# Twelve down projections as seven products of halves, in a two-layer streaming encoder on eight cores

**Profile.** How to read it: one execution, slowest core, us unless ns; L and a number is a source line. 1 busy time by engine, 2 the same in 40 slices (tenths; PEclk the granted TensorE clock), 3 DMA queues, 4 the chain that set the end, 5 groups by cost and what they waited for, 6 DMA issues and landing times.

```text
span 2637.2 us, 38044 instructions; the slowest of 8 cores (2627.9 to 2637.2 us)
## 1 busy us (share of the span) xinstructions
PE 2567.2 (97%) x13030; PEld 1229.1 (47%) x13030; DVE 1587.9 (60%) x2382; ACT 684.2 (26%) x1179; POOL 337.0 (13%) x548
## 2 busy tenths in 40 slices
PE   6999989899999999999999999999999999999998
PEld 3585534344444444444444444444444444444443
DVE  5523977745478463784638736487356855379722
ACT  4522114222142221322222222322113222131221
POOL 3101012111111011101111100200101001010100
PEclk9999999999999999999999999999999999999999
DMA  9899997996478764844546554564647646463442
GB/s 209 177 205 190 233 214 177 205 216 217 150 214 223 199 221 155 253 171 152 205 168 223 180 180 167 177 224 173 193 170 198 201 159 217 152 207 127 140 184 102
DMA packets 151724, 496.17 MB, mean 188 GB/s; under 512 B 85200, under 2 KB 85584, under 8 KB 108400
## 3 DMA queue, kind: packets, MB, share of 16 engines
q1 hardware_dynamic: 136848, 406.90, 45.8%
q0 software_dynamic: 14688, 86.83, 18.6%
HBM read 482.98 MB, written 63.96 MB: 207 GB/s over the span
## 4 chain that ended last, share of the span: by engine, by line
PE 90%; DMA 6%; DVE 1%; issue 1%; POOL 1%; ACT 0%; SPq 0%; DVEq 0%; POOLq 0%; ACTq 0%
PE ps L452 55%; PE ps L616 20%; PE ps L460 12%; DMA sb_wr<-w_units 3%; DMA kept<-sb_wr 3%; PE ps L642 1%; PE ps L444 1%; DMA kept<-sb_h 1%; DVE sb_h L1120 0%; PE ps L504 0%; DMA sb_h<-x 0%; PE ps L488 0%; POOL sb_rsd L1404 0%; PE ps L466 0%; DVE sb_Fall L1239 0%
## 5 line engine op out<-in xcount | busy, mean ns | idle before, releaser
L452 PE MATMUL ps<-sb_hA,sb_wr 128*128 128x512 bf16 (+1 forms) x4160 | 834.8, 362 | 0.8 <-DVE sb_h L1120 0.8
L452 PE MATMUL ps<-sb_hB,sb_wr 128*128 128x512 bf16 (+1 forms) x3200 | 692.2, 378 | 12.6 <-DMA sb_wr<-w_units 8.8
L1170 DVE SCALAR_TENSOR_TENSOR sb_acc<-sb_hc,sb_cw,sb_acc 128x512 f32<-128x512 bf16 x960 | 671.8, 756 | 0.0
L452 PEld LDWEIGHTS ps<-sb_hA,sb_wr 128*128 128x128 bf16 x4160 | 406.3, 98 | 420.0 <-issue 2.7
L616 PE MATMUL ps<-sb_wr,sb_actT 128*128 128x512 bf16 x2612 | 572.2, 380 | 3.4 <-DVE sb_h L1120 3.4
L452 PEld LDWEIGHTS ps<-sb_hB,sb_wr 128*128 128x128 bf16 x3200 | 311.4, 98 | 384.9 <-issue 19.0
L1133 DVE TENSOR_TENSOR sb_actT<-ps,sb_Fall 128x512 bf16<-128x512 f32 (+2 forms) x376 | 247.5, 659 | 342.0 <-PE ps L452 326.6
L888 ACT ACTIVATE sb_Fall<-ps 128x512 f32<-128x512 f32 (+2 forms) x376 | 214.3, 572 | 879.1 <-PE ps L452 665.6
L1120 DVE TENSOR_TENSOR sb_h<-ps,sb_h 128x512 f32<-128x512 f32 x256 | 163.8, 686 | 415.7 <-PE ps L616 342.9
L616 PEld LDWEIGHTS ps<-sb_wr,sb_actT 128*128 128x128 bf16 x2612 | 254.2, 98 | 310.5 <-issue 9.2
L802 ACT ACTIVATE sb_hnt<-sb_h 128x1024 bf16<-128x1024 f32 x161 | 169.0, 1052 | 343.2 <-DVE sb_h L1120 335.2
(11 more groups left out here) (119 smaller groups left out, 1125.0 us busy)
## 6 DMA issues: line engine op xcount, KB each, us to landing
sb_wr<-kept SPq DMA_DIRECT2D x240, 1024.0 KB, 6.0
sb_wr<-w_units POOLq DMA_DIRECT2D x53, 1024.0 KB, 16.3
sb_wr<-kept SPq DMA_DIRECT2D x52, 896.0 KB, 4.7
kept<-sb_wr SPq DMA_DIRECT2D x36, 1024.0 KB, 16.3
sb_g<-grow SPq DMA_DIRECT2D x38, 512.0 KB, 9.6
sb_h<-x SPq DMA_DIRECT2D x33, 512.0 KB, 11.9
out<-sb_h POOLq DMA_DIRECT2D x28, 512.0 KB, 3.5
sb_wr<-w_units POOLq DMA_DIRECT2D x10, 896.0 KB, 13.5
```

Of the source, the lines that this page charges most:

```text
L452: i = e.matmul(p[:, 0:n], view[:, k, oc * 128:(oc + 1) * 128], src[:, k, seg[0]:seg[1]], start=k == 0, stop=k == KC - 1)
L1170: e.scalar_tensor_tensor(out=acc[:, c, :], in0=src, scalar=col, in1=acc[:, c, :], op0=ALU.mult, op1=ALU.add).then_inc(*S.tap.up((t, c, j)))
```

**Timings so far.**

- time, median of 3 runs: 2638.82 us (2638.42 to 2650.28)
- span of the profiled execution, slowest core: 2637.2 us (cores 2627.9 to 2637.2)
- granted TensorE clock, mean of each core: 0.994 to 0.996
- busy: PE, DVE, ACT, POOL: 2567.2, 1587.9, 684.2, 337.0 us
- chain that ended last: PE 90%, DMA 6%, DVE 1%
- mean DMA rate: 188 GB/s
- convolution taps on DVE (L1170): 960, 756 ns each

**Computes.**

```python
# layer 0
z = rmsnorm(h, g0) @ even_w_in                       # 1024 -> 1536
h = h + concat(mixer_a(gelu(z[:1024])), mixer_b(z[1024:])) @ even_w_out
h = h + swiglu(rmsnorm(h, f0), wg[0], wu[0], wd[0])
# layer 1
z = rmsnorm(h, g1) @ odd_w_in                        # 1024 -> 2560
h = h + concat(mixer_c(z[:1024]), mixer_d(z[1024:])) @ odd_w_out
h = h + swiglu(rmsnorm(h, f1), wg[1], wu[1], wd[1])
return rmsnorm(h, final_g)

def swiglu(h, wg, wu, wd):                           # wd: 2816 x 1024
    return (silu(h @ wg) * (h @ wu)) @ wd
```

**Change tried.** Let A be a tile's activations (512 rows by 2816) and B the down weights (2816 by 1024), each cut into four quarters: A by rows and by inner index, B by inner index and by output columns. For tiles two to seven, in both layers, the output is gathered from seven products of quarters or sums of quarters in place of eight: `a11 b11`, `a12 b21`, `s2 t2`, `s3 t3`, `s1 t1`, `a22 t4`, `s4 b22`, each 22 products of 128x512. VectorE forms the four sums of activations (`act_sum`, 128 x 2816 elements each, bf16) at each projection, between its additions to `sb_h`; products that share a bank go on gathering in it, with another product between them (`n` is the product's number, `g` the block of 128 rows in a half; banks `sa` for n = 0, 2, 4, 6, `sb` for 1, `sf` for 3 and 5). The four sums of weights (`t1` to `t4`) are made once for each layer from the bf16 copies: during the layer-0 up projections of tile 2 (layer 0's weights) and of tile 3 (layer 1's), six further units pass through the ring, each with four quarters of two inner blocks (the sixth of one); VectorE subtracts them in place, and ScalarE's queue stores the results to DRAM. A down projection streams 77 blocks of 128x512 in 11 units, where it streamed 44 in 6. The taps are finished by step 16 or 20 of the up projections, the LayerNorm's steps are put between the additions, and rows two and three of a tile come first in the norms behind a down projection.

```diff
...
+KH = FC // 2
+PRODUCTS = ("a11", "a12", "s2", "s3", "s1", "a22", "s4")
+STREAM = {"b11": 0, "b21": KH, "t2": 2 * KH, "t3": 3 * KH, "t1": 4 * KH, "t4": 5 * KH, "b12": 6 * KH, "b22": 7 * KH}
+ST_PARTS = ((0, 8), (8, 16), (16, 23), (23, 30), (30, 37), (37, 44), (44, 52), (52, 59), (59, 66), (66, 72), (72, 77))
+QUAD = ("b11", "b21", "b12", "b22")
 H = "halo"
+CONV_END = (16, 20)
+QUAD_SUM = {4: 0, 8: 2, 12: 4, 16: 6, 20: 8, 21: 10}
+QUAD_STORE = {5: 0, 9: 2, 13: 4, 17: 6, 21: 8}
...
+def seven(lead, t):
+
+    return t >= 2
+
+
+def border(t, gi):
+
+    return (2, 3, 0, 1) if gi in (2, 4) and seven(gi // 4, t) else tuple(range(NB))
...
+    def up(lead, js, quads=None):
         out = []
         for j in js:
             out += [("kn", "gate", lead, j * 512, 512), ("kn", "up", lead, j * 512, 512)] if j < 5 else [("gu", lead)]
+            out += [("quad", quads, 2 * j, min(2 * j + 2, KH))] if quads is not None else []
         return out
 
-    def down(lead, half):
+    def down(lead, t, half):
+        if seven(lead, t):
+            return [("st", lead, a, b) for a, b in ST_PARTS if (a >= 4 * KH) == half]
         return [("down", lead, half, a, b) for a, b in KPARTS]
...
+def quads_in(lead, t):
+
+    return {(0, 2): 0, (0, 3): 1}.get((lead, t))
...
+    def entries(lead, name, k, n):
+        return st_d[lead].ap()[:, (STREAM[name] + k) * 512:(STREAM[name] + k + n) * 512]
+
+    def home(u):
+
+        if u[0] == "st":
+            shift = KH if u[2] >= 6 * KH else 0
+            return st_d[u[1]].ap()[:, (u[2] + shift) * 512:(u[3] + shift) * 512]
+        if u[0] == "down":
+            return entries(u[1], "b12" if u[2] else "b11", u[3], u[4] - u[3])
...
+        if gi in (2, 4) and seven(gi // 4, t):
+            return S.resid, ("st", gi // 4, t, 6 if b < 2 else 5, b % 2)
         return S.resid, (("o0", t, b, 1), ("dn", 0, t, 1, b), ("o1", t, b, 1), ("dn", 1, t, 1, b))[gi - 1]
+
+    def half_act(i, j):
+        return actT[:, i * KH:(i + 1) * KH, 32 + j * 256:288 + j * 256]
+
+    def s1_of(lead):
+        flat = hB[:].rearrange("p k t -> p (k t)")[:, 4096 - KH * 256:4096] if lead else \
+            mixE[:].rearrange("p k t -> p (k t)")[:, 0:KH * 256]
+        return flat.rearrange("p (k t) -> p k t", t=256)
...
+                if quads_in(lead, t) is not None:
+                    quad(quads_in(lead, t), 2 * j)
...
+        def ffn_down_seven(lead, t):
+            parts, opened = ST_PARTS, []
+            ps, mine = {}, []
+            for n, name in enumerate(PRODUCTS):
+                if n in (0, 1, 3):
+                    for g in range(2):
+                        group = {0: "sa", 1: "sb", 3: "sf"}[n], lead, t, g
+                        ps[n, g] = take(group)
+                        if n != 1:
+                            mine.append(bank_of[group])
+                            held.add(bank_of[group])
+                for g in range(2):
+                    if n in (2, 4, 5, 6):
+                        w.wait_ge(S.resid, ("st", lead, t, {2: 0, 4: 2, 5: 3, 6: 4}[n], g))
+                        ps[n, g] = ps[3 if n == 5 else 0, g]
+                if name[0] == "s":
+                    w.wait_ge(S.ssum, (lead, t, name))
+                for gs in ((0, 1),) if n < 6 else ((0,), (1,)):
+                    for k in range(KH):
+                        at_entry = n * KH + k
+                        j = next(j for j, (a, b) in enumerate(parts) if a <= at_entry < b)
+                        if j == len(opened):
+                            opened.append(use())
+                        pos, (view,) = opened[j]
+                        w.wait_ge(*loaded(pos))
+                        if n < 2:
+                            w.wait_ge(*made(lead, t, n * KH + k))
+                        for g in gs:
+                            rows_ = actT[:, k + (KH if name in ("a12", "a22", "s4") else 0),
+                                         cols(g + (2 if name in ("s3", "a22") else 0))]
+                            if name == "s1":
+                                rows_ = s1_of(lead)[:, k, g * 128:(g + 1) * 128]
+                            i = e.matmul(ps[n, g][:], rows_, view[:, at_entry - parts[j][0], :],
+                                         start=n in (0, 1, 3) and k == 0, stop=k == KH - 1, skip_group_check=n not in (0, 1, 3))
+                            if k == KH - 1:
+                                i.then_inc(*S.ps.up(("st", lead, t, n, g)))
+                        if n < 6 and at_entry + 1 == parts[j][1]:
+                            if k == KH - 1:
+                                release(S.ps, ("st", lead, t, n, 1))
+                            else:
+                                i.then_inc(*S.wread.up(pos))
+                                release(S.wread, pos)
+                if n == 6:
+                    release(S.ps, ("st", lead, t, n, 1), sum(b > n * KH for a, b in parts))
+                yield n
+            held.difference_update(mine)
+
+        def quad(lead, k):
+            pos, _ = use()
+            release(S.tsum, (pos, "t4"))
...
+                if seven(0, i + 1):
+                    for n in ffn_down_seven(0, i + 1):
+                        if n == 0:
+                            ln_sums(i)
...
+                if seven(1, i):
+                    for n in ffn_down_seven(1, i):
+                        if n == 0:
+                            pooling()
+                        if n == 3:
+                            two = [use(), use()]
+                            for b in out_even(i + 2, two):
+                                pass
+                            release(S.ps, ("o0", i + 2, NB - 1, 1), 2)
+                        if not by_dma(nt, i + 2, 1):
+                            for b in {4: (0, 1), 5: (2, 3)}.get(n, ()):
+                                tr(i + 2, 1, b)
...
+        def quad_store(lead, k):
+            pos = quad_pos[lead, k]
+            view = unit_views(pos)[0]
+            for q, name in enumerate(("t1", "t4", "t3", "t2")):
+                w.wait_ge(S.tsum, (pos, name))
+            for q, name in enumerate(("t1", "t4", "t3", "t2")):
+                n = units[pos][3] - k
+                e.dma_start(out=entries(lead, name, k, n), in_=view[:, q, :, :].rearrange("p k n -> p (k n)")).then_inc(
+                    *S.qkeep[slots[pos]].up((pos, name) if q < 3 else pos))
...
+                    if quads is not None and fc in QUAD_STORE:
+                        quad_store(quads, QUAD_STORE[fc])
+                    if i and fc == CONV_END[i == 1]:
+                        ln_squares(i)
+                if quads is not None:
+                    quad_store(quads, KH - 1)
...
+        def quad_sums(lead, k):
+            pos = quad_pos[lead, k]
+            b11, b21, b12, b22 = (unit_views(pos)[0][:, q, :, :].rearrange("p k n -> p (k n)") for q in range(4))
+            w.wait_ge(S.load[slots[pos]], pos)
+            e.tensor_tensor(out=b11, in0=b12, in1=b11, op=ALU.subtract).then_inc(*S.tsum.up((pos, "t1")))
+            w.wait_ge(S.tsum, (pos, "t1"))
+            e.tensor_tensor(out=b12, in0=b22, in1=b12, op=ALU.subtract).then_inc(*S.tsum.up((pos, "t3")))
+            w.wait_ge(S.tsum, (pos, "t3"))
+            e.tensor_tensor(out=b22, in0=b22, in1=b11, op=ALU.subtract).then_inc(*S.tsum.up((pos, "t2")))
+            w.wait_ge(S.tsum, (pos, "t2"))
+            e.tensor_tensor(out=b21, in0=b21, in1=b22, op=ALU.subtract).then_inc(*S.tsum.up((pos, "t4")))
+
+        def act_sum(lead, t, name):
+            a11, a12, a21, a22, s1 = half_act(0, 0), half_act(1, 0), half_act(0, 1), half_act(1, 1), s1_of(lead)
+            if name == "s1":
+                w.wait_ge(*(S.act, (lead, t, FC - 1, esegs(t)[-1] if lead == 0 else (0, T))))
+                i = e.tensor_tensor(out=s1, in0=a21, in1=a22, op=ALU.add)
+            elif name == "s3":
+                w.wait_ge(S.ssum, (lead, t, "s1"))
+                i = e.tensor_tensor(out=a21, in0=a11, in1=a21, op=ALU.subtract)
+            elif name == "s2":
+                w.wait_ge(S.ssum, (lead, t, "s3"))
+                w.wait_ge(S.ps, ("st", lead, t, 0, 1))
+                i = e.tensor_tensor(out=a11, in0=s1, in1=a11, op=ALU.subtract)
+            else:
+                w.wait_ge(S.ssum, (lead, t, "s2"))
+                w.wait_ge(S.ps, ("st", lead, t, 1, 1))
+                i = e.tensor_tensor(out=a12, in0=a12, in1=a11, op=ALU.subtract)
+            i.then_inc(*S.ssum.up((lead, t, name)))
+
+        def add_product(lead, t, n, g):
+            group = ("sa", "sb", "sa", "sf", "sa", "sf", "sa")[n], lead, t, g
+            b, half = ((g, 0), (g, 0), (g + 2, 0), (g + 2, 1), (g + 2, 1), (g + 2, 0), (g, 1))[n]
+            rows = h_of(t, b)[:, half * 512:(half + 1) * 512]
+            w.wait_ge(S.ps, ("st", lead, t, n, g))
+            if n in (1, 4, 5):
+                w.wait_ge(S.resid, ("st", lead, t, {1: 0, 4: 3, 5: 2}[n], g))
```

(141 more changed lines are left out.)

198 lines of the change are left out of this document (115 added, 83 removed).

**Outcome.** The edit cost 1.8% of the run time.

The kernel with the change took 2693.43 us, median of 5 runs (lowest 2687.71), beside 2640.93 for the kernel before: a ratio of 1.0179 with a 95% interval of 1.0155 to 1.0203, so about 47 us slower. Two of the five runs were disturbed on one die and have no part in the ratio. The profiled execution has a span of 2686.7 us, 49.5 more than before.

What follows compares the result with a forecast made beforehand. TensorE was taken to bound the kernel. 57 us saved, less 36 for weight-sum waits and 15 for output-bank and end waits, gave 6 us gained, about 10 with shorter stores and loads: 2628 us, range 2596 to 2662.

Steps and rivals of the forecast that it cites:

- 36 us, all of it waiting: Both layers' weight sums: waits of 4 to 5 us, three among up steps and one for the stream; 18 us each layer.
- Each projection saves 4.75 us, 57 in all: Twelve down projections: each loses 22 products of 0.216 us, 4.75 us, taking 57 us off TensorE's chain.
- six more from the gap between the halves of a layer-0 projection: Layer-0 down projections: the 0.9 us lost between halves goes, 6 us set against the second bank's 18.
- VectorE's sums of activations lie beside TensorE: Down projections: six further additions and four sums mostly hidden; s2 needs its sum only after two products, 9.5 us.
- 77 blocks in 33 us just keep up: Down projection's weight stream: 77 blocks in 33 us should just keep up, helped by four units loaded ahead.
- A summed unit holds its buffer for about 17 us, of which TensorE waits 4 to 5: Up projections with sums: chain about 17 us, weights wanted 12.1 us after VectorE may start; 4 to 5 us waiting, three times.
- The projection's stream waits once behind each stretch, 4 to 5 us: Down projection behind the summing up steps: its stream waits once for a held buffer, 4 to 5 us each layer.
- The odd output product's second bank waits 3 us in six places, 18 in all: Behind layer-0 projections: bank waits for an addition behind two scalings, about 3 us in six places, 18 less 6.
- The end costs 3 us: The last tile's end: costs 3 us more.
- the worse case: Two summing stretches: stores and loads slow each other, 12 us a wait, about 2675 us; slower overall given 0.23.
- all eight that the forecast counts: Buffer waits of 4 to 5 us: three among up steps and one for the projection's stream, in each layer.

**Why the prediction was wrong.**

The forecast was 2628 us (2596 to 2662), about 10 us faster, with a chance of 0.23 for slower; the kernel became about 47 us slower.

The main cause is the making of the weight sums in two stretches, the up projections of layer 0 of tiles 2 and 3. With the sums left out and everything else kept, the kernel took 64 us less than with the change (0.9935 of the time before, 0.9912 to 0.9957), so the sums alone turn a gain of 17 us into a loss of 47. The forecast had them at 36 us, all of it waiting. In the two turns they cost 62 us: 46 of waiting, more than forecast mainly because VectorE reached the first sum of each stretch 8 us later than assumed, and 16 of products that ran slowly behind the waits, which the forecast did not price. The rest of the miss is 20 us in two waits elsewhere and 7 in a wait that was forecast at its length alone.

The trace of the kernel before already has VectorE's lag, and the forecast left it out. In the turn of tile 2 before, VectorE ends its last scaling (first line) and begins the activation product of step 0 (second line) 13.9 us after TensorE's first up product (third line):

```profile
639.40 1.28 DVE L1057 SCALAR_TENSOR_TENSOR sb_h<-sb_h,sb_rsd,sb_g 128x1024 f32<-128x1024 f32 x1 [2.19 <-POOL sb_rsd L1404]
640.60 0.69 DVE L1133 TENSOR_TENSOR sb_actT<-ps,sb_Fall 128x512 bf16<-128x512 f32 x1
...
626.70 76.13 PE L452 MATMUL ps<-sb_hA,sb_wr 128*128 128x512 bf16 x352 [0.40 <-DVE sb_h L1120]
```

Point by point, with the profiled execution's 49.5 us (a stretch has 352 up products in 22 steps of 16; VectorE makes an activation product and taps behind each step):

- *Each projection saves 4.75 us, 57 in all, and six more from the gap between the halves of a layer-0 projection.* Right. In a turn without sums the time from the start of the layer-1 projection to the next up products is 47.4 us after and 52.1 before; the layer-0 projection takes 33.7 and 39.1, the lost gap of 0.7 us included. That makes 61 us over the twelve.
- *VectorE's sums of activations lie beside TensorE, and 77 blocks in 33 us just keep up.* Right: in the turns without weight sums no product waits for the stream.
- *A summed unit holds its buffer for about 17 us, of which TensorE waits 4 to 5.* The mechanism and the chain's length were right: 16.7 us from the activation product of step 4 to the first product with the new weights. The length was luck in part: the store took 3.5 us and not 5.2, and 1.4 us of issuing it were not in the sum. This is the step that failed: where the chain starts. The forecast let VectorE begin as TensorE ends the step; in fact VectorE still had the four scalings of the final norm of an older tile to do, each behind GpSimd's power, and began the activation product of step 0 at 638.6 us, 14 us after TensorE's first up product, and that of step 4 at 650.0, when TensorE had ended the step at about 642. So the first wait was 12.5 us, not 4.5, with 3.1 and 1.7 behind it: 17.3 us in this stretch and 15.8 in the other, against 13.5 forecast for each. With the sums placed two steps earlier, and the same bytes, the first wait fell to 6.5 us and the kernel took about 21 us less. With VectorE's subtractions and as much traffic or more (254 GB/s in place of 223 and 233) beside the ring, no wait for weights was left among the up products: there it is the held buffer that costs, not the traffic.
- *The projection's stream waits once behind each stretch, 4 to 5 us.* It waited 8.7 us behind the first and 4.6 behind the second. The chain in front of the first is the last full unit's: four subtractions of 1.3 to 1.6 us in place of 0.7, store and load. How much of the projections' loss (10.8 and 6.8 us) would remain without the held buffer is open: of the two runs that did the work beside the ring, one starved the stream by its copies, the other made VectorE wait for its transfers.
- *Not in the sum: TensorE's clock.* Behind most of the waits it ran at the lower level. The 352 up products of tile 2 took 99.4 us, 17.3 of them in gaps; the other 82 are 6 more than the 76.1 before, at a granted clock of 0.90. In all, TensorE's busy time fell by 28 us where 57 us of work had gone; the other 29 us we put down to the clock. Of these, 16 are in the stretches and the projections behind them and 9.5 in the odd output products. This is the term that was missing altogether.
- *The odd output product's second bank waits 3 us in six places, 18 in all.* The wait was 3.2 us in each of five turns, as forecast (in the sixth another wait stood there), but the products behind it mostly ran slowly: the stage took 17.3 to 20.2 us in place of 14.0, 25.5 us more in the five turns, 9.5 of them the clock's. Doing that addition ahead of the two scalings brought the stage back to 14.0 us and the kernel about 14 us (0.9935 to 0.9881, measured without the sums); up to 2.9 us of wait for transposed rows took part of it back.
- *Not in the sum: two waits elsewhere.* The odd output product in the turn of tile 2 lost 8.7 us to weight units that still come by casting loads (16.8 us from issue to landing in the second of its waits; it did so without the sums too, 6.9 us of waits), and the layer-1 projection of tile 6, now shorter than the LayerNorm that runs beside it, ends in a wait of 7.4 us. With 3.9 us of smaller waits in it, the clock, and less the 3.4 us that TensorE waited there before, that is 11.5 us.
- *The end costs 3 us.* Right: from the end of the last projection's products to the end of the span 14.7 us, 11.7 before.

Added: -61 for the products, +44 for the up products of the two stretches, +18 for the projections behind, +25 for the odd outputs, +20 for the two other waits, +3 for the end, -2 at the start: 47 of 49.5 us.

The range's upper bound of 2662 failed because all the waits were priced as idle time alone, and because the worse case (waits of 12 us, 2675 us) was put down to stores and loads that slow each other. The first waits did reach 12.5 and 10.8 us, but for another reason: the transfers were no slower than the forecast read them (3.5 us for the store and 5.8 for the load in the first chain, 2.8 to 3.5 and 4.7 to 6.3 in all eight), the chain merely began late. The 2675 also fits six such waits only; all eight that the forecast counts would make about 2693.

**What to carry to other kernels.**

A unit that goes through a weight ring and is read, changed and written back holds its buffer far longer than one that is only read: count from the moment at which the slowest engine really gets to it, found in that engine's own timeline of the kernel before, and give such work a buffer outside the ring, or an early place. Where TensorE is dense, price each new wait of some microseconds with the slow products behind it as well, from stretches in the trace that show a lower granted clock. Work that a shorter stage used to hide (a LayerNorm, a casting load, a scaling in front of an addition) becomes a wait as soon as the stage shrinks.

**What the runs showed of the hardware.**

Two things were not expected. A wait of the same 3.2 us in the same place cost between 3.4 and 6.2 us: the odd output stage took 17.3, 18.7, 19.0, 20.1 and 20.2 us in five turns, with a granted clock of 1.00 in the first and 0.83 in the last two.

And VectorE's bf16 subtractions took about twice as long while GpSimd was adding in SBUF. The timeline of both engines after, at the end of the first stretch:

```profile
721.37 1.32 DVE L1230 TENSOR_TENSOR sb_wr<-sb_wr 128x1024 bf16<-128x1024 bf16 x1
722.09 1.72 POOL L1725 TENSOR_TENSOR sb_Fall<-sb_acc 128x512 f32<-128x512 f32 x1
...
722.79 1.57 DVE L1232 TENSOR_TENSOR sb_wr<-sb_wr 128x1024 bf16<-128x1024 bf16 x1
723.77 1.71 POOL L1728 TENSOR_TENSOR sb_Fall<-sb_Fall 128x512 f32<-128x512 f32 x1
```

and VectorE in the second stretch, with no GpSimd work between 1001 and 1061 us:

```profile
1012.50 0.69 DVE L1230 TENSOR_TENSOR sb_wr<-sb_wr 128x1024 bf16<-128x1024 bf16 x1
1013.29 0.69 DVE L1232 TENSOR_TENSOR sb_wr<-sb_wr 128x1024 bf16<-128x1024 bf16 x1
```

1.57 us beside GpSimd, 0.69 alone; GpSimd's own additions went from 1.28 to 1.71 us. The Trainium skill (SBUF — State Buffer, section "SBUF: two separate sides") says that VectorE with two SBUF inputs and a GpSimd operation that reads SBUF contend for one pair of ports, which only one of them holds at a time. The trace agrees in that both engines' instructions became longer; it does not show who held the ports. The 0.69 us for 1024 bf16 elements, as long as 512 in fp32 took before, also agrees with what the skill says of two-input operations (VectorE: DVE Perf Modes, section "The perf-mode tier table"): with bf16 operands in SBUF twice the rate of fp32 ones or of operands in PSUM.
